# Gathering the experts' rows with plain fp32 products instead of a rounded part and a rest

**Trace summary.** The page is one execution under the profiler, slowest core; times in us unless marked ns, Lnnn a source line. Parts: engine busy times, 40 slices in busy tenths (PEclk is TensorE's granted clock), DMA queues, the critical chain, the costliest instruction groups (busy, mean ns, idle before and its releaser), DMA issues.

```text
span 1595.9 us, 16614 instructions
## 1 busy us (share of the span) xinstructions
PE 1437.6 (90%) x6370; PEld 724.9 (45%) x6370; DVE 540.3 (34%) x1008; ACT 421.9 (26%) x822; POOL 7.4 (0%) x20
## 2 busy tenths in 40 slices
PE   6986999989998989889989869998999988988988
PEld 5964875742222222222278658757322222222222
DVE  4462675751111111111154546667311111111112
ACT  4552544221111111111145335432211111111111
POOL 0000000000000000000000000000000000000000
PEclk9999999989999999999989989998999999999999
DMA  6544324599999999999925342337999999999994
GB/s 205 189 157 159 106 106 158 203 388 421 420 421 421 418 421 420 421 420 420 371 94 195 106 159 106 122 144 295 390 421 421 420 421 421 421 420 420 421 421 190
DMA packets 107945, 488.82 MB, mean 306 GB/s; under 512 B 14593, under 2 KB 35153, under 8 KB 58706
## 3 DMA queue, kind: packets, MB, share of 16 engines
q1 hardware_dynamic: 107858, 487.65, 76.4%
HBM read 486.57 MB, written 1.05 MB: 306 GB/s over the span
## 4 chain that ended last, share of the span: by engine, by line
SPq 39%; PE 38%; DVE 10%; DMA 6%; ACT 4%; issue 2%; ACTq 0%; DVEq 0%
SPq L600 26%; SPq L605 13%; PE psA L1024 7%; PE psG L682 7%; PE psA L682 6%; DMA ew<-in_moe_w_up 5%; PE psG L883 4%; PE psT L1057 3%; PE psG L925 3%; DVE a_lo L1420 2%; PE psG L1070 2%; PE psO L864 1%; ACT hn L1239 1%; PE psT L652 1%; ACT a_hi L1133 1%
## 5 line engine op out<-in xcount | busy, mean ns | idle before, releaser
L1024 PE MATMUL psA<-ew,xe 128*32 128x512 f32 x2048 | 478.3, 626 | 66.6 <-DMA ew<-in_moe_w_up 59.1
L1024 PEld LDWEIGHTS psA<-ew,xe 128*32 128x32 f32 x2048 | 140.5, 114 | 401.9 <-issue 398.0
L1057 PE MATMUL psT<-ew,ptb 128*32 128x512 f32 x1024 | 232.1, 595 | 1.5 <-ACT ptb L1316 1.5
L1846 DVE SCALAR_TENSOR_TENSOR ptb<-ptb,psA 64x256 f32<-64x256 f32 x64 | 26.8, 419 | 477.9 <-ACT ptb L1310 477.9
L1420 DVE TENSOR_TENSOR a_lo<-ring,a_hi 128x2048 fp32r<-128x2048 f32 (+2 forms) x56 | 119.9, 2162 | 118.7 <-ACT a_hi L1133 118.6
L1858 DVE COPY ysb<-psT 64x512 f32<-64x512 f32 x64 | 44.1, 689 | 288.3 <-PE psT L1057 288.3
L1310 ACT ACTIVATE ptb<-psA 64x256 f32<-64x256 f32 x64 | 24.2, 378 | 433.8 <-PE psA L1024 433.8
L1057 PEld LDWEIGHTS psT<-ew,ptb 128*32 128x32 f32 x1024 | 54.0, 109 | 167.6 <-issue 165.5
L1070 PE MATMUL psG<-ysb,share 128*128 128x512 f32 x256 | 126.4, 617 | 1.8 <-DVE ysb L1858 1.8
L1326 ACT ACTIVATE ysb<-psT 64x512 f32<-64x512 f32 x64 | 37.8, 591 | 326.2 <-PE psT L1057 321.1
L1133 ACT ACTIVATE a_hi<-ring 128x2048 fp32r<-128x2048 f32 (+2 forms) x56 | 99.7, 1805 | 47.6 <-DMA ring<-in_w_gate 31.2
(11 more groups left out here) (280 smaller groups left out, 1288.5 us busy)
## 6 DMA issues: line engine op xcount, KB each, us to landing
ew<-in_moe_w_gate SPq DMA_DIRECT2D x128, 1024.0 KB, 26.3
ew<-in_moe_w_up SPq DMA_DIRECT2D x128, 1024.0 KB, 26.6
ew<-in_moe_w_down SPq DMA_DIRECT2D x128, 1024.0 KB, 26.7
ring<-in_w_gate SPq DMA_DIRECT2D x32, 1024.0 KB, 5.4
ring<-in_w_in SPq DMA_DIRECT2D x20, 884.0 KB, 4.8
ring<-in_w_branch SPq DMA_DIRECT2D x8, 1024.0 KB, 4.9
ring<-in_w_out SPq DMA_DIRECT2D x8, 1024.0 KB, 10.5
ring<-in_nsa_w_k SPq DMA_DIRECT2D x4, 1024.0 KB, 5.6
```

Of the source, the lines that this page charges most:

```text
L1024: m = pe.matmul(psA[lo:lo + CAP, :], xe[:, h, x, c, :], w[x][:, :, c, :], start=(c == 0), stop=(c == KC - 1))
L1057: m = pe.matmul(psY[lo:lo + CAP, f, :], hidT[:, h, j, CAP * x:CAP * (x + 1)], w[x][:, j, 512 * f:512 * f + 512], start=(j == 0), stop=(j = ...
```

**Starting point.**

- time, median of 3 runs: 1595.9 us (1595.77 to 1598.1)
- profiled execution: time, span: 1597.78 us, 1595.9 us
- mean granted TensorE clock: 0.957
- PE / DVE / ACT busy: 90% / 34% / 26%
- HBM read: 486.57 MB, 306 GB/s over the span
- share of the chain that ended last: SPq (DMA issue) 39%, PE 38%, DVE 10%, DMA 6%, ACT 4%, issue 2%
- gather products (line 1000): 326.0 to 336.4 us in layer 0, and again from 1115.1 us in layer 1

**Computes.**

```python
T, D, E = 256, 1024, 64          # tokens, width, experts; top-2
h = h + merged @ w_out[l]
xf = rms_norm(h, ffn_norm[l]).reshape(T, D)
# grp: best group; top_val, top_loc: best two experts inside it
expert_id = (grp[:, None] * 8 + top_loc).reshape(2 * T)
order = jnp.argsort(expert_id)                   # (token, expert) pairs by expert
...
def expert_block(args):
    tok, e = args
    xt = xf[tok]                                 # the gather
    return (jax.nn.silu(xt @ w_gate[e]) * (xt @ w_up[e])) @ w_down[e]
```

**Modification.** The rows are written once, unsplit, as plain fp32 (`rows_in`), and the one-hot is plain fp32 as well. Each (slice, half) takes one fp32 product instead of two fp32r products: 16 instead of 32 in a layer. VectorE's subtraction that made the rest (one for each half of the tokens) is gone, and TensorE waits for ScalarE's copy in its place.

```diff
--- before.py
+++ after.py
@@ -195,7 +195,7 @@
     "sm", "exp", "sink", "sinkexp", "pv", "oc",
     "wo_hi", "wo_lo", "m_hi", "wo_half",
     "h",
-    "gather_hi", "gather_lo", "xs_a", "xs_d",
+    "rows_in", "xs_a", "xs_d",
     "gexp_in", "gexp", "texp_in", "texp",
     "router0", "oh", "place", "tab",
     "p01", "pad", "diag") + tuple(f"w{i}" for i in range(NRAW + NHI))
@@ -269,9 +269,8 @@
         wo_hi = [over("wo_hi0", "zx", [P, 2048]), over("wo_hi1", "zx", [P, 2048], skip=8192),
                  over("wo_hi2", "ring", [P, 2048], skip=8192 * 3), over("wo_hi3", "ring", [P, 2048], skip=8192 * (NRAW + NHI))]
         wo_lo = [over(f"wo_lo{i}", "ring", [P, 2048], skip=8192 * (NRAW + i)) for i in range(4)]
-        gather_hi = over("gather_hi", "gt", [P, NT, D], skip=16384)
-        gather_lo = over("gather_lo", "gt", [P, NT, D], skip=24576)
-        onehot = over("onehot", "oall", [P, NT, PAIRS])
+        rows_in = over("rows_in", "gt", [P, NT, D], F32, skip=16384)
+        onehot = over("onehot", "oall", [P, NT, PAIRS], F32)
 
         psT = ctx.enter_context(nc.psum_tensor("psT", [P, 2, 512], F32))
         psG = ctx.enter_context(nc.psum_tensor("psG", [P, 2, 2, 512], F32))
@@ -993,13 +992,11 @@
                     g = G_use(pe, ("ga", i))
                     for t in range(NT):
                         if not i:
-                            pe.wait_ge(S["gather_lo"], t + 1)
+                            pe.wait_ge(S["rows_in"], t + 1)
                             pe.wait_ge(S["p01"], t + 1)
                         for j in range(2):
-                            for part in (gather_hi, gather_lo):
-                                m = pe.matmul(g[:, j, :], part[:, t, 2 * i + j:D:KC], onehot[:, t, :],
-                                              start=(t == 0 and part is gather_hi),
-                                              stop=(t == NT - 1 and part is gather_lo))
+                            m = pe.matmul(g[:, j, :], rows_in[:, t, 2 * i + j:D:KC], onehot[:, t, :],
+                                          start=(t == 0), stop=(t == NT - 1))
                     m.then_inc(S["g"], 1)
                 pe.wait_ge(S["diag"], 1)
                 g = G_use(pe, "rows")
@@ -1282,8 +1279,8 @@
                     act.wait_ge(S["ms2"], t + 1)
                     act.activation(rms[:, t:t + 1], rms[:, t:t + 1], ACT.Sqrt).then_inc(S["rms2"], 1)
                     act.wait_ge(S["rstd2"], t + 1)
-                    act.activation(gather_hi[:, t, :], h[:, t, :], ACT.Copy, scale=rstd[:, t:t + 1])\
-                        .then_inc(S["gather_hi"], 1)
+                    act.activation(rows_in[:, t, :], h[:, t, :], ACT.Copy, scale=rstd[:, t:t + 1])\
+                        .then_inc(S["rows_in"], 1)
                 act.wait_ge(S["gexp_in"], 1)
                 act.activation(g8b, g8b, ACT.Exp).then_inc(S["gexp"], 1)
                 act.wait_ge(S["texp_in"], 1)
@@ -1703,13 +1700,6 @@
                     dve.reciprocal(rstd[:, t:t + 1], rms[:, t:t + 1]).then_inc(S["rstd2"], 1)
                     dve.wait_ge(S["rstd2"], t + 1)
 
-                def rest_of_rows(t):
-
-                    dve.wait_ge(S["gather_hi"], t + 1)
-                    STT(out=gather_lo[:, t, :], in0=h[:, t, :], scalar=rstd[:, t:t + 1],
-                        in1=gather_hi[:, t, :].bitcast(F32), op0=ALU.mult, op1=ALU.subtract)\
-                        .then_inc(S["gather_lo"], 1)
-
                 gl, el = lg[:, :, 0:GROUPS], lg[:, :, GROUPS:]
                 rank8, rank64 = C("rank8"), C("rank64")
 
@@ -1750,7 +1740,6 @@
                 for q in range(2):
                     hT_out(0, q)
                 h_add(1, 0)
-                rest_of_rows(0)
                 dve.wait_ge(S["router0"], 1)
                 logits = psG[:, G_AT["router"] % 2]
                 decide(0, logits)
@@ -1761,7 +1750,6 @@
                 logits, done = G_ready(dve, "router")
                 decide(1, logits)
                 dve.sem_inc(done, 1)
-                rest_of_rows(1)
                 link(TT(oh2, oh, oh1, ALU.subtract))
 
                 g = psG[:, G_AT["pos"] % 2]
@@ -1776,7 +1764,7 @@
                 slots = C("slot")
                 for t in range(NT):
                     link(TS(onehot[:, t, :], slots, d1[:, t:t + 1], None, ALU.is_equal))
-                    STT(out=onehot[:, t, :], in0=slots, scalar=d2[:, t:t + 1], in1=onehot[:, t, :].bitcast(F32),
+                    STT(out=onehot[:, t, :], in0=slots, scalar=d2[:, t:t + 1], in1=onehot[:, t, :],
                         op0=ALU.is_equal, op1=ALU.add).then_inc(S["p01"], 1)
 
                 TT(g8b, gl, gmx.unsqueeze(2).broadcast_to([P, NT, GROUPS]), ALU.subtract).then_inc(S["gexp_in"], 1)
```

**Effect.** The kernel now needs 0.74% more time.

The changed kernel takes 1609.05 us (median of six, 1606.65 to 1612.3) against 1597.7 us for the kernel before in the same comparison: ratio 1.0074, 95% interval 1.0059 to 1.0089. It is slower by some 12 us (9 to 14); 1593.8 us had been forecast.

A forecast was written before the change was run, and what follows sets the result against it. The prediction took TensorE and VectorE in turn to bound the kernel where the change acts, DMA later. VectorE's 0.35 plus TensorE's 0.7 gave about 1.05 us a layer, 2.1 us in all: 1593.8 us, range 1591.5 to 1596.6.

The forecast's parts named there:

- A plain fp32 product costs 0.44 us: In each layer's gather on TensorE: sixteen plain fp32 products at 0.44 us each cost 7.05 us at full clock.
- At half clock the fp32 product costs what the pair did, 0.86 us: In the gather's first part, at granted clock 0.50: five or six products replace their rounded pairs at an unchanged 0.86 us.
- The second subtraction is worth only 0.35 us of its 1.28 us: On VectorE ahead of the placement arithmetic, which needs TensorE's products anyway: only about 0.35 us is on the path.
- What the gather's end moves, the end moves: After the gather the weight stream is nearly full, so time gained there reaches the kernel's end, once in each layer.
- TensorE's saving of 0.6 to 0.8 us, less a little for VectorE's evictions: In each layer's gather: ten products at 0.44 instead of 0.50 us, a little lost to evictions between bank pairs.
- The rival named: Whole gather at half clock takes 13.8 us, 3.4 more, less 0.35, twice: 1602 us; chance of slower 0.08.

**Why the prediction was wrong.**

The main cause: on TensorE a plain fp32 product of 512 columns costs 0.86 us at full clock, in two instructions of 0.43 us each, where the two rounded (fp32r) products that it replaces cost 0.49 us together. The change took away half of the products and not one of the instructions: 32 matmul records in a layer before and after, each now 0.43 us instead of 0.245. The gather went from 10.43 to 16.89 us. With the fp32 products put in alone, and VectorE's subtraction kept, the kernel was slower by 0.79% (0.61 to 0.98), as much as with the whole change (0.74%, 0.59 to 0.89).

What was said, step by step:

- **A plain fp32 product costs 0.44 us. Wrong, by a factor of two; this is the step that failed.** It was read off the chain that ended last, where 32 records of fp32 work elsewhere in the kernel took 14.10 us, as if a record were a product. The trace before held the count: line 1007 issues two plain fp32 products in its loop, and one layer shows four records of it in 1.9 us. Set right, the sum is 16 x 0.86 = 13.8 us at full clock for the new gather and 32 x 0.245 = 7.8 us for the old: 5.9 us more for each layer. The Trainium skill says on its page "FP8 and Floating Point Precision", section "TensorE Precision Notes", that true fp32 takes four passes through the array. The traces agree: 0.86 us at 2.4 GHz is some 2,060 cycles for 512 columns, four a column.
- **At half clock the fp32 product costs what the pair did, 0.86 us. Wrong for the same reason.** The weight loads of consecutive records start 0.85 us apart there, so a product takes some 1.7 us. And the gather spent longer at half clock: by the granted clock in stretches of one microsecond it rose 5.8 us after the gather's start instead of 4.7, which adds some half a microsecond to the 5.9, an estimate.
- **The second subtraction is worth only 0.35 us of its 1.28 us, as the place products come last behind it. Right in kind and nearly in size.** The gather starts 3.93 instead of 4.36 us after the first place product, 0.43 us earlier in each layer, and VectorE idles 0.80 us for TensorE where the subtraction was. With the subtraction put back, the start moves to 4.36 us again.
- **What the gather's end moves, the end moves. Right.** The stretch from the first place product behind the decisions to the first expert product grew by 6.04 and 6.00 us. From there to the same place product of layer 1 it is 771.33 us in both traces, and from layer 1's first expert product to the end 467.55 us before and 467.49 after. The weight stream, which runs full later, can't make it up, as its next loads wait for the buffers that the gather and the first expert products hold: in the changed kernel DMA moved 93 GB/s in the gather's last 6 us.
- **TensorE's saving of 0.6 to 0.8 us, less a little for VectorE's evictions. No saving was there.** Where the products really are halved, with one rounded product in place of two and no subtraction, the same stretch shortens by only 0.9 and 1.0 us, and 0.43 us of that is the earlier start. TensorE then waits up to 1.40 us for VectorE to give banks back, and its clock stays at half throughout.
- **The rival named, that fewer and longer products let the clock rise later (1602 us), had the right side and mostly the wrong reason.** The clock did rise later, but that made about half a microsecond a layer. With TensorE kept busy through its pause, so that layer 0's gather ran at granted clock 1.00 throughout, that gather still took 14.10 us and the kernel was 0.56% (0.39 to 0.72) slower than before. The rival's 13.8 us for a whole gather at half clock rested on the same halved price; it is about what the gather takes at full clock, so that the forecast of this side was partly luck.

A strided weight load was the other candidate. With the rows laid out contiguously, in a single run, the loads at full clock fell from 0.31 to 0.19 us, and the products still started 0.43 us apart.

So per layer: 5.9 us for the dearer products, about 0.5 us for the longer time at half clock (both make 16.89 - 10.43 = 6.46), less 0.43 us for the earlier start, 6.0 us; twice that is 12.0 us, and the measured difference is 9 to 14 us. How much the clock adds varies from run to run: fp32 gathers of 15.5 to 17.0 us were seen.

**What to carry to other kernels.**

Count the products in the source against the records in the trace before pricing one: a plain fp32 product shows as two records, and the price is that of both. A split into a rounded part and a rest, two fp32r products, is then cheaper on TensorE than one fp32 product (0.49 against 0.86 us for 512 columns), and what it costs besides is another engine's time: two subtractions of 1.28 us on VectorE, of which 0.43 us a layer lay on the path here. Before halving an engine's work, look which chain stands behind it: leaving out half of the gather's rounded products, and the subtractions with them, was worth about 1 us a layer, where half of the gather's time is 5 us.

**What the runs showed of the hardware.**

With less work on TensorE its clock stayed low for longer. With 16 rounded products in a layer, in groups with waits of 0.3 to 1.4 us between them, the granted clock stayed at 0.50 from before TensorE resumed at 322.39 us to past 336 us, 14 us, and in layer 1 from 1107.50 to past 1121 us. In the kernel before, in the changed kernel and in the runs with the subtraction kept or the rows laid out without a stride it rose 7 to 11 us after TensorE had resumed. The records of the lighter gather ran at 0.43 us each instead of 0.245. That may have taken part of its gain; no run separates it from the waits for VectorE.

With four fp32 products added in TensorE's pause of 4.4 us before the place products, the engine did the same work in both layers, with idle times of 0.91 and 1.29 us ahead of the gather. The clock stayed at 1.00 in layer 0, and in layer 1 it fell to 0.50 at the gather's start, near 1115 us, and was back at 1.00 by 1119 us. So the filler is no sure way to hold the clock.
